# First x tile and first weight piece loaded and split alone, parameter work moved behind the first splits

### What is the reference?

```python
h = rmsnorm(x, norm_mix)                      # x: 512 tokens x 1024
proj = h @ w_in                               # split into q, k, v, z, xbc, dt, lru columns
xbc = silu(causal_depthwise_conv(xbc, conv_w, conv_b))
a = -exp(a_log)                               # parameters: 8 and 512 numbers
log_a = -8.0 * softplus(-lru_lambda) * ...    # the sign and the scale, in outline
...
```

### What was edited?

The four x loads become tile 0, tiles 1 to 3, tiles 4 and 5, tiles 6 and 7; the first two go through ScalarE's queue, the others through SyncE's. The first weight half is loaded and split as columns 0 to 255 (the first step) and columns 256 to 1023 (the next three), and the first matmuls wait for the first piece alone. ScalarE does the whole `h.act` before the exponential and the softplus, and VectorE the whole `h.dve` before its part of the softplus; the load of `lw` stays behind the softplus in ScalarE's program.

```diff
@@ -314,7 +314,7 @@
                 yield
 
 
-def pe_by_tile(k, chunks, part, ready, then=None):
+def pe_by_tile(k, chunks, part, ready, then=None, first=None):
 
     t = k.nc.tensor
     for i in range(KT + len(chunks) - 1):
@@ -322,7 +322,11 @@
             kk = i - lag
             if not 0 <= kk < KT:
                 continue
-            pe_half_begin(k, ch, kk)
+            if first is not None and kk < 2:
+                for mark in first if kk == 0 else (ch.halves[0].hi_made[0], ch.halves[0].lo_made[0]):
+                    t.wait_ge(*mark)
+            else:
+                pe_half_begin(k, ch, kk)
             if lag == 0:
                 for mark in ready(kk):
                     t.wait_ge(*mark)
@@ -649,6 +653,9 @@
         last.then_inc(self.rows.sem)
 
 
+X_PARTS = [(0, 1), (1, 3), (4, 2), (6, 2)]
+
+
 class FirstEntry:
 
 
@@ -660,6 +667,7 @@
         self.hi_made, self.lo_made = k.marks("h_hi", KT), k.marks("h_lo", KT)
         self.sq, self.added, self.mean = k.marks("x_sq", KT), k.marks("x_sq_add", KT - 1), k.marks("x_sums", 1)
         self.root = Root(k, self.mean[0], 0, 1, k.r_tok)
+        self.piece_there, self.piece_hi, self.piece_lo = k.marks("loads", 1, 16), k.marks("split_hi", 1), k.marks("split_lo", 1)
         self.row, self.half = k.marks("row", 1), k.marks("tok_half", 1)
         k.bank_free[1] = self.row[0]
 
@@ -670,7 +678,37 @@
 
     def pe_first(self, chunks, part):
 
-        pe_by_tile(self.k, chunks, part, lambda n: [self.lo_made[n]])
+        pe_by_tile(self.k, chunks, part, lambda n: [self.lo_made[n]], first=[self.piece_hi[0], self.piece_lo[0]])
+
+    def load_piece(self):
+
+        k, h = self.k, self.k.halves[0]
+        k.nc.sync.dma_start(h.raw[:, 0:256], k.dram["w"][h.chunk][:, 0:256]).then_inc(self.piece_there.sem, 16)
+
+    def load_rest(self):
+
+        k, h = self.k, self.k.halves[0]
+        k.nc.sync.dma_start(h.raw[:, 256:h.cols], k.dram["w"][h.chunk][:, 256:h.cols]).then_inc(h.there.sem, 16)
+
+    def piece_high(self):
+        a, h = self.k.nc.scalar, self.k.halves[0]
+        a.wait_ge(*self.piece_there[0])
+        a.activation(h.hi[:, 0:256], h.raw[:, 0:256], ACT.Copy).then_inc(self.piece_hi.sem)
+
+    def rest_high(self):
+        a, h = self.k.nc.scalar, self.k.halves[0]
+        a.wait_ge(*h.there[0])
+        a.activation(h.hi[:, 256:h.cols], h.raw[:, 256:h.cols], ACT.Copy).then_inc(h.hi_made.sem)
+
+    def piece_low(self):
+        v, h = self.k.nc.vector, self.k.halves[0]
+        v.wait_ge(*self.piece_hi[0])
+        v.tensor_tensor(h.lo[:, 0:256], h.raw[:, 0:256], h.hi[:, 0:256].bitcast(F32), ALU.subtract).then_inc(self.piece_lo.sem)
+
+    def rest_low(self):
+        v, h = self.k.nc.vector, self.k.halves[0]
+        v.wait_ge(*h.hi_made[0])
+        v.tensor_tensor(h.lo[:, 256:h.cols], h.raw[:, 256:h.cols], h.hi[:, 256:h.cols].bitcast(F32), ALU.subtract).then_inc(h.lo_made.sem)
 
     def pe_sums(self):
         self.k.nc.tensor.wait_ge(*self.consts_there)
@@ -689,8 +727,9 @@
 
     def high(self, n):
         k, a = self.k, self.k.nc.scalar
-        if n % 2 == 0:
-            a.wait_ge(*self.there[n // 2])
+        for there, (at, _) in zip(self.there, X_PARTS):
+            if n == at:
+                a.wait_ge(*there)
         a.activation(k.hhi[:, self.tile(n)], k.x[:, self.tile(n)], ACT.Copy, scale=self.gain(n)).then_inc(self.hi_made.sem)
 
     def square(self, n):
@@ -699,8 +738,9 @@
 
     def act(self):
         self.high(0)
-        weight_hi(self.k, 0, 0)
+        self.piece_high()
         self.high(1)
+        self.rest_high()
         self.square(0)
         for n in range(2, 5):
             self.high(n)
@@ -737,8 +777,10 @@
     def dve(self):
         k, v = self.k, self.k.nc.vector
         self.low(0)
-        weight_lo(k, 0, 0, e=v)
-        for n in range(1, 6):
+        self.piece_low()
+        self.low(1)
+        self.rest_low()
+        for n in range(2, 6):
             self.low(n)
         for n in range(1, 4):
             self.add(n)
@@ -1726,7 +1768,7 @@
         self.lam, self.half_bias, self.neg_a = self.small[:, 0:4], self.small[:, 4:12], self.small[:, 12:20]
 
         self.h = FirstEntry(k, there, lambda n: k.p1("norm_mix", n), at_z)
-        self.lw_there = k.marks("lw", 1, 16)
+        self.lw_there = k.marks("loads", 1, 16)
         self.prep = k.marks("m1_prep", 7)
         self.sp = [(k.marks("sp_dve", 10), k.marks("sp_act", 2)) for _ in range(2)]
         self.exp_a = k.marks("m1_exp_a", 2)
@@ -1843,15 +1885,15 @@
     def act(self):
         k, a = self.k, self.k.nc.scalar
         a.wait_ge(*self.par_there)
+        self.h.act()
         a.activation(self.neg_a, k.p1("a_log", 0, 8), ACT.Exp).then_inc(self.exp_a.sem)
         softplus_act(k, self.sp[0], self.room[:, 0:4], self.room[:, 32:36])
-        self.h.act()
         a.dma_start(self.lw[:, :], k.dram["lw"]).then_inc(self.lw_there.sem, 16)
         weight_hi(k, self.xch[0].c + 2)
         a.wait_ge(*self.lw_there[0])
         a.activation(self.dw_hi[:, :], self.lw[:, 1024:1088], ACT.Copy).then_inc(self.exp_a.sem)
         self.h.act_row()
-        a.wait_ge(*self.prep[4])
+        a.wait_ge(*self.prep[2])
         for j in range(8):
             self.act_xbc(j)
             if j % 3 == 1:
@@ -1928,18 +1970,18 @@
         for r in self.raw:
             v.memset(r[:, 0:3], 0.0)
         v.memset(small[:, 32:64], 1.0).then_inc(prep.sem)
-        v.tensor_scalar(self.lam, k.p1("lru_lambda", 0, 4), -1.0, None, ALU.mult).then_inc(prep.sem)
-        v.wait_ge(*prep[1])
-        softplus_dve(k, self.sp[0], self.lam, room[:, 0:4], room[:, 32:36], room[:, 64:68], small[:, 32:36])
-        v.wait_ge(*self.sp[0][0][9])
-        v.tensor_scalar(self.lam, self.lam, -4.0, None, ALU.mult).then_inc(prep.sem)
         o = PAR1["lru_ba"][0]
         v.tensor_scalar(self.half_bias, k.par1[:, o:o + 8], 0.5, None, ALU.mult).then_inc(prep.sem)
         o = PAR1["ssd_conv_w"][0]
         v.tensor_scalar(self.conv_half[:, :], k.par1[:, o:o + 40], 0.5, None, ALU.mult).then_inc(prep.sem)
+        self.h.dve()
+        v.tensor_scalar(self.lam, k.p1("lru_lambda", 0, 4), -1.0, None, ALU.mult).then_inc(prep.sem)
+        v.wait_ge(*prep[3])
+        softplus_dve(k, self.sp[0], self.lam, room[:, 0:4], room[:, 32:36], room[:, 64:68], small[:, 32:36])
+        v.wait_ge(*self.sp[0][0][9])
+        v.tensor_scalar(self.lam, self.lam, -4.0, None, ALU.mult).then_inc(prep.sem)
         v.wait_ge(*self.exp_a[0])
         v.tensor_scalar(self.neg_a, self.neg_a, -1.0, None, ALU.mult).then_inc(prep.sem)
-        self.h.dve()
         self.h.dve_root()
         v.wait_ge(*self.h.row[0])
         for j in range(9):
@@ -3439,7 +3481,7 @@
     def __init__(self, k):
         self.k = k
         nc = k.nc
-        self.x_there = [k.marks(f"x{n}", 1, 16) for n in range(4)]
+        self.x_there = [k.marks(f"x{n}", 1, 16) for n in range(len(X_PARTS))]
         self.const_there, self.par1_there, self.par_there = k.marks("const", 1, 16), k.marks("par1", 1, 16), k.marks("par", LAYERS, 16)
         self.later_there, self.stored = k.marks("const_later", 1, 16), k.marks("out", 4, 16)
         p1 = lambda name: (lambda n: k.p1(name, n))
@@ -3472,7 +3514,8 @@
 
     def load_x(self, queue, n):
 
-        o = slice(n * 2 * T, (n + 1) * 2 * T)
+        at, tiles = X_PARTS[n]
+        o = slice(at * T, (at + tiles) * T)
         queue.dma_start(self.k.x[:, o], self.k.dram["x"][:, o]).then_inc(self.x_there[n].sem, 16)
 
 
@@ -3486,7 +3529,7 @@
     early = CONST_COLS["dist"][0]
     a.dma_start(k.par1[:, :], k.dram["p1"]).then_inc(m.par1_there.sem, 16)
     m.load_x(a, 0)
-    m.load_x(a, 2)
+    m.load_x(a, 1)
     a.dma_start(k.consts[:, 0:early], k.dram["c"][:, 0:early]).then_inc(m.const_there.sem, 16)
     for s in m.stages:
         s.act()
@@ -3511,8 +3554,10 @@
 def sp_program(m):
     k, s = m.k, m.k.nc.sync
     early = CONST_COLS["dist"][0]
-    weight_load(k, k.halves[0])
-    m.load_x(s, 1)
+    entry = m.stages[0].h
+    entry.load_piece()
+    entry.load_rest()
+    m.load_x(s, 2)
     weight_load(k, k.halves[1])
     m.load_x(s, 3)
     for h in k.halves[2:SLOTS + 2]:
```

### What did one profiled run look like?

How to read it: one execution, slowest core, us unless ns; L and a number is a source line. 1 busy time by engine, 2 the same in 40 slices (tenths; PEclk the granted TensorE clock), 3 DMA queues, 4 the chain that set the end, 5 groups by cost and what they waited for, 6 DMA issues and landing times.

```text
span 3201.9 us, 44579 instructions
## 1 busy us (share of the span) xinstructions
PE 3155.0 (99%) x17592; PEld 2700.0 (84%) x17592; DVE 1332.3 (42%) x2571; ACT 1194.1 (37%) x2116; POOL 1336.5 (42%) x865
## 2 busy tenths in 40 slices
PE   8999999999999999999999999999999999999998
PEld 7887888898888988888888889888998889798887
DVE  7575533115330445645453304331055655353311
ACT  5454323233232344554432223322344554433221
POOL 4442444443444342452344444444533254334443
PEclk9999999999999999999999999999999999999999
DMA  4221233332333241232223332333332123223332
GB/s 160 79 67 47 86 106 92 99 112 73 99 89 102 87 133 54 67 99 60 80 79 104 93 94 86 100 101 102 113 107 67 54 81 92 61 73 105 99 99 67
DMA packets 80942, 285.28 MB, mean 89 GB/s; under 512 B 8928, under 2 KB 11360, under 8 KB 80480
## 3 DMA queue, kind: packets, MB, share of 16 engines
q1 hardware_dynamic: 79728, 278.59, 29.2%
q10 hardware_dynamic: 1008, 3.84, 0.3%
HBM read 280.30 MB, written 2.10 MB: 88 GB/s over the span
## 4 chain that ended last, share of the span: by engine, by line
PE 90%; DVE 4%; POOL 2%; ACT 2%; issue 1%; DMA 0%; ACTq 0%; DVEq 0%; POOLq 0%
PE bank L269 22%; PE bank L271 22%; PE bank L270 22%; PE bank L277 4%; PE bank L278 4%; PE bank L279 4%; PE bank L1426 3%; POOL wlo L263 2%; PE bank L1399 2%; PE bank L1411 1%; PE bank L3301 1%; PE bank L3327 1%; DVE m_xbc L2126 1%; PE bank L567 1%; ACT whi L249 0%
## 5 line engine op out<-in xcount | busy, mean ns | idle before, releaser
L263 POOL TENSOR_TENSOR wlo<-raw,whi 128x1024 fp32r<-128x1024 f32 (+3 forms) x775 | 1215.3, 1583 | 1542.6 <-ACT whi L249 1508.5
L269 PE MATMUL bank<-hhi,whi 128*128 128x512 f32 x2080 | 824.7, 396 | 12.3 <-DVE wlo L263 10.6
L270 PE MATMUL bank<-hlo,whi 128*128 128x512 f32 x2110 | 822.0, 390 | 0.0
L271 PE MATMUL bank<-hhi,wlo 128*128 128x512 f32 x2080 | 811.1, 390 | 0.0
L249 ACT ACTIVATE whi<-raw 128x1024 fp32r<-128x1024 f32 (+2 forms) x502 | 500.4, 1030 | 352.0 <-PE bank L271 282.8
L269 PEld LDWEIGHTS bank<-hhi,whi 128*128 128x128 f32 x2080 | 391.2, 188 | 94.4 <-issue 16.0
L270 PEld LDWEIGHTS bank<-hlo,whi 128*128 128x128 f32 x2110 | 397.1, 188 | 81.1 <-issue 1.0
L271 PEld LDWEIGHTS bank<-hhi,wlo 128*128 128x128 f32 x2080 | 390.8, 188 | 82.2
L269 PE MATMUL bank<-ff_ahi,whi 128*128 128x512 f32 x660 | 256.7, 389 | 0.0
L271 PE MATMUL bank<-ff_ahi,wlo 128*128 128x512 f32 x660 | 256.7, 389 | 0.0
L270 PE MATMUL bank<-ff_alo,whi 128*128 128x512 f32 x630 | 245.1, 389 | 0.0
(11 more groups left out here) (430 smaller groups left out, 5605.7 us busy)
## 6 DMA issues: line engine op xcount, KB each, us to landing
raw<-wstream SPq DMA_DIRECT2D x508, 512.0 KB, 3.6
raw<-wstream SPq DMA_DIRECT2D x20, 256.0 KB, 2.6
xa_v<-memT ACTq DMA_DIRECT2D x2, 1024.0 KB, 4.9
outT<-x SPq DMA_DIRECT2D x4, 512.0 KB, 2.8
raw<-wstream SPq DMA_DIRECT2D x4, 420.0 KB, 4.2
x<-xT ACTq DMA_DIRECT2D x2, 512.0 KB, 7.7
x<-xT SPq DMA_DIRECT2D x2, 512.0 KB, 7.8
consts<-consts SPq DMA_DIRECT2D x1, 1004.0 KB, 6.7
```

The source lines that it names most:

```text
L263: last = g.tensor_tensor(h.lo[:, o:o + step], h.raw[:, o:o + step], h.hi[:, o:o + step].bitcast(F32), ALU.subtract)
L269: t.matmul(out, l[0], r[0], start=start, stop=False)
L270: t.matmul(out, l[0], r[1], start=False, stop=False)
L271: return t.matmul(out, l[1], r[0], start=False, stop=stop)
```

### How fast was the old version?

| what | value |
|---|---|
| median of 3 runs | 3203.7 us (3203.65 to 3205.49) |
| the profiled execution: its own time, its span | 3203.2 us, 3201.9 us |
| busy share of the span: PE, DVE, ACT, POOL | 99%, 42%, 37%, 42% |
| share of PE in the chain that ended last | 90% |
| granted TensorE clock over the span | 0.998 |
| first matmul starts | 10.65 us |
| PE idle between 60 and 80 us | 0.29 us |

### Faster or slower?

Change in run time: +0.13%.

The changed kernel takes 3208.28 us (median of 22 runs, 3205.53 to 3209.98), the kernel before 3204.1 us (22 runs beside them, 3202.52 to 3206.22). The ratio is 1.0013, with a 95% interval of 1.0007 to 1.0019: slower by 2.2 to 6.1 us. The profiled execution took 3207.28 us.

The account below looks back on a forecast made before the run. The prediction took the start as bound by the first splits, then by the serial chain through the row copy and convolutions to z; the copy's 1.5 us delay gave 3203.7 + 1.5 = 3205.2 us, range 3201.5 to 3208.0 us.

Parts of the forecast that it names:

- The direction: Whole kernel: slightly slower and within 0.2%; chances faster by over 0.2% 0.04, within 0.2% 0.89, slower by over 0.2% 0.07.
- the place: Start of the kernel: only the first 75 us can move.
- Only the row matters, not the first matmul: First 75 us: the chain runs through the row copy at 32.05 us and VectorE's convolutions to the z product, 74.75 us.
- The first matmul near 8 us: TensorE's start: first matmul 2.5 us earlier, with tile 0 half the former load, parameter work moved and shorter splits.
- Tiles 1 to 3 land late: ScalarE's queue: split of tile 1 at 10 us instead of 9.19, sums of squares ending near 28 us instead of 26.84.
- the load of lw: ScalarE before the row copy: lw issued some 1.5 us on, load 3.7 us; copy at 33.6 us against 32.05.
- What came after the row was taken over unchanged: From the row copy onward: the copy's 1.5 us delay alone was added to the kernel's time.

### Why was the prediction wrong in size?

The prediction said 3205.2 us, 1.5 us over the time that it started from (3203.7 us), in a range that ended at 3208.0. The changed kernel took 3208.28 us, 4.2 us over the 3204.1 us of the kernel before beside it. The direction and the place were right, the size was not.

**The main cause.** The change lays two delays on the serial way from the squares of x to the norm's row, and TensorE has to wait for what comes of it. The norm's row, which starts the convolutions on VectorE, comes 2.91 us later (its first product at 35.59 instead of 32.68 us), and TensorE, which needs what stands behind those convolutions, goes on with the block's z columns at 78.87 instead of 75.21 us, 3.66 us later. Two parts make it. First, the squares end 1.96 us later, because ScalarE now waits until 10.43 us for x tiles 1 to 3, one load of 768 KB, and splits the rest of the first weights behind it. Second, the softplus stands between the last addition of the squares and the reading of their mean, which is worth the other 1.70 us. Each was run alone: with the loads changed and the softplus left in front, z came 1.76 us late, exactly the delay of its sums; with the softplus moved and the loads left, 2.26 us late, of which 0.64 us was a later landing of x in that execution. With the x loads put back to their old places in the changed kernel, 1.63 of the 3.66 us went away.

**Step by step.**

- *Only the row matters, not the first matmul, so the change is worth what the row copy on ScalarE moves.* Right in its first half: the first matmul came at 8.87 instead of 10.65 us and nothing came of it; with the loads changed alone it came 2.59 us earlier, and z still 1.76 us later. Wrong in its second: the row copy moved by 2.46 us (32.05 to 34.51), the first product with the row by 2.91, z by 3.66.
- *The first matmul near 8 us.* Too early by 0.87 us. The prediction missed that ScalarE's first table load, which stood at 2.92 us ahead of everything, now stands behind the wait for tile 0 (5.63 us) and takes its 1.28 us there. It is off the chain, since ScalarE then waits for tiles 1 to 3 anyway.
- *Tiles 1 to 3 land late, since they are where the second load of ScalarE's queue was; the split of tile 1 at 10 us, the sums near 28 us.* Right in mechanism, 0.43 and 0.80 us short in size (10.43 and 28.80 us).
- *Behind the sums, the load of lw (a block of small weights, 544 KB, of which ScalarE splits a part just ahead of the row copy) holds the row copy, which comes at 28 + 1.5 + 3.7 + 0.4 = 33.6 us, 1.5 us late, and that is the sum.* This is the step that failed: it had the wrong wait. The prediction saw the softplus behind the sums on VectorE, but let it cost only the later issue of lw and put its delay of the mean's reading at nothing. The row copy came at 34.51 us, but it did not set the chain: with lw loaded early the copy came 0.48 us earlier, and the first product with the row stayed at 35.59 us. What holds it is on VectorE. The 3.3 us of softplus put off the reading of the mean by 2.0 us (3.23 instead of 1.21 us behind the last addition), then comes GpSimd's root, then a scaling of 128 x 4 numbers that ends at 35.67 us. Of the 2.0 us, 1.07 was slack (28.05 to 32.68 us before, 32.03 to 35.59 us after): before, that scaling had ended at 31.69 us, and the product waited until 32.68 us for the row, whose matmuls TensorE reached in its own order at 31.41 us, 2.1 us after the root had ended; now the product follows the scaling.
- *What came after the row was taken over unchanged.* Wrong by 0.75 us: the first convolution step took 1.55 instead of 0.76 us, because it now falls into GpSimd's weight split (33.25 to 38.19 us), which before had ended at 34.23 us, ahead of that step. In all four kernels with the softplus behind the splits that step ends some 0.56 us behind the split; in the other two it starts behind the split and takes 0.76 us. No run moved the split, so this part is read from the traces.

The sum from the rows is 1.96 + 2.02 - 1.07 + 0.75 = 3.66 us; the medians say 4.2 us, with 2.2 to 6.1 us as interval. In the two profiled executions the rest can be followed: the changed kernel loses 1.5 us more in a stretch at 80 us in which TensorE was granted half its clock, the kernel before loses 1.2 us net in one at 2544 us, and 4.0 us are left, the difference of the two spans.

**Two waits behind these numbers.** GpSimd's split and VectorE's operations meet in the traces: the 128 x 4 scaling takes 2.36 us when it starts just behind the start of the first of two split instructions (33.31 and 33.25 us), and it ends with it (35.67 and 35.65 us), where others of that size take 0.16 us. The Trainium skill, in "SBUF — State Buffer", section "SBUF: two separate sides", says that GpSimd and some VectorE operations share a pair of ports as an exclusive lock, and that what comes second waits for the whole of the first; the trace agrees, with 2.36 against 0.16 us. Whether the scaling is one of the operations that the page names (two inputs, or a two-port mode) no run here shows. And the load of x tiles 1 to 3, 768 KB, took 8.75 us to land while the 16 DMA engines together moved 345 GB/s (2 to 10 us), at which 768 KB alone would take 2.3 us. The Trainium skill, in "DMA: Bandwidth & Descriptors", section "Queues, rings and completion order", says that each DMA engine takes turns between its queues by the packet; the trace agrees in so far as the first two loads of SyncE's queue landed (2.4 and 4.2 us after their issue) while this one was under way; the turns themselves no run here shows.

### What carries over to other kernels?

Follow the serial path through to where TensorE comes back, and ask for each moved piece of work which slack it stood in: the softplus cost nothing that reached z while it stood ahead of the first splits, and 1.6 to 1.7 us where it stood between a sum and its use. Cutting the first load small starts an engine early, but what it needs second must not be tied to a larger load further back on the same queue: with x tile 1 in a load of its own its split started 1.64 us earlier. Work put in front of a handshake between engines (read the mean, root, transpose, copy) is paid for even on an engine with free time on the average: VectorE was 42% busy, and it read the mean at 32.03 us, though TensorE had the sums at 29.97 us.

### What did the runs show of the hardware?

TensorE's granted clock fell to half in short stretches, at different places in the executions of these kernels, which do the same work. Busy time of TensorE (and its matmuls), its granted clock, the DMA share and GB/s in one stretch of the changed kernel:

```profile
80.20:83.80 3.60, 3.60 (x20) 0.53 0.19 74
```

and in the same stretch of the kernel with the early load of lw:

```profile
80.20:83.80 3.60, 3.60 (x33) 1.00 0.18 73
```

20 matmuls ran in it instead of 33, at close to 1.2 GHz instead of 2.4, and in both kernels TensorE had waited for z for about 2 us just ahead (1.96 and 1.95 us). So the drop does not follow from the wait alone. The kernel before, in its profiled execution, had such a stretch at 2544 us (granted clock 0.50, behind an idle of 1.83 us); the changed one did not have it there (1.00). The kernel with the loads alone, which had waited only 0.30 us for z, had none between its start and its end. Those with the softplus moved alone, and with the x loads back in their old places, had two each, near 1308 and 2564 us (0.50 to 0.52).

Such a stretch costs 1.4 to 1.5 us, of which up to 0.3 us came back behind it. Matched matmul by matmul, TensorE is 3.66 us late at 78.87 us in the changed kernel and 5.16 us at 89 us; behind the stretch of the kernel before at 2544 us it is 4.0 us late, as the spans are. The kernel with the x loads in their old places is 2.03 us late at z and ends 3.8 us late, with two stretches against one.

The times follow the same pattern. Each run lists its granted clock over the whole span to three digits; medians in us by that clock, with the number of runs:

| granted clock | before | loads alone | softplus alone | changed, x loads in their old places | changed |
|---|---|---|---|---|---|
| 0.999 | 3202.55 (9) | 3204.45 (3) | 3203.97 (2) | none | 3205.53 (1) |
| 0.998 | 3204.29 (15) | 3205.28 (6) | 3205.34 (7) | 3205.32 (3) | 3207.75 (15) |
| 0.997 | 3206.02 (3) | 3207.33 (2) | 3207.07 (2) | 3208.36 (8) | 3209.56 (6) |

At one clock, a kernel with one of the two delays is 1.0 to 2.3 us over the kernel before, and the changed kernel, with both, 3.0 to 3.5 us; the marks said 1.6 to 2.0 and 3.66 us. The medians over all runs do not order the experiments so, because 8 of the 11 runs with the x loads in their old places stood at 0.997, against 3 of the 27 before. Some groups hold one to three runs, and they were formed after the runs were seen. Whether the change itself makes these stretches more frequent was not tried.
